# Small stream loads behind the memory weights, modulation columns loaded as rows, gate exponentials on ScalarE

**Trace summary.** How to read it: one execution, slowest core, us unless ns; L and a number is a source line. 1 busy time by engine, 2 the same in 40 slices (tenths; PEclk the granted TensorE clock), 3 DMA queues, 4 the chain that set the end, 5 groups by cost and what they waited for, 6 DMA issues and landing times. The chain is left out here.

```text
span 2537.5 us, 28697 instructions
## 1 busy us (share of the span) xinstructions
PE 2007.1 (79%) x10478; PEld 1078.5 (43%) x10478; DVE 1403.2 (55%) x3575; ACT 721.0 (28%) x2069; POOL 583.7 (23%) x529
## 2 busy tenths in 40 slices
PE   7998785666786767777686556669998999999998
PEld 5665343111443242343252111116875544886543
DVE  4556865678777456878557977452424422013433
ACT  1132422333353223353323333220014310004230
POOL 0001442444344324334333444410000000000000
PEclk9998898777897887888797778779999999999999
DMA  6636999999999999999999999994742242540431
GB/s 233 222 131 232 398 405 369 416 421 421 414 377 390 394 411 403 378 374 390 412 414 413 371 421 421 421 368 169 265 140 80 91 165 86 183 160 19 153 112 57
DMA packets 207464, 742.39 MB, mean 293 GB/s; under 512 B 29598, under 2 KB 69534, under 8 KB 141784
## 3 DMA queue, kind: packets, MB, share of 16 engines
q0 software_dynamic: 73728, 536.90, 52.1%
q1 hardware_dynamic: 120612, 199.73, 22.8%
q10 hardware_dynamic: 12984, 3.94, 0.7%
HBM read 739.39 MB, written 1.12 MB: 292 GB/s over the span
## 5 line engine op out<-in xcount | busy, mean ns | idle before, releaser
L2018 PE MATMUL psum<-expert_rows,coefs_on_diagonal 64*64 64x512 f32 x4096 | 654.8, 746 | 406.7 <-ACT coefs_on_diagonal L2436 406.6
L2125 DVE SCALAR_TENSOR_TENSOR expert_rows<-expert_rows,x 128x1024 f32<-128x1024 f32 x512 | 626.2, 1225 | 382.0 <-DMA expert_rows<-in_peer_uv,expert_ids 376.5
L2616 POOL DMA_INDIRECT expert_rows<-in_peer_uv,expert_ids x512 | 579.2, 1131 | 1092.4 <-PE psum L2018 834.0
L2018 PEld LDWEIGHTS psum<-expert_rows,coefs_on_diagonal 64*64 64x64 f32 x4096 | 142.7, 155 | 741.0 <-ACT coefs_on_diagonal L2436 554.5
L317 PE MATMUL psum<-xT,ring 128*128 128x256 f32 (+2 forms) x1472 | 321.3, 380 | 2.0 <-DMA ring<-in_mlstm_w_in 2.0
L2426 ACT ACTIVATE gelu_dots<-dots 128x2 f32<-128x2 f32 x256 | 52.1, 203 | 868.7 <-DVE expert_rows L2125 868.5
L317 PEld LDWEIGHTS psum<-xT,ring 128*128 128x128 f32 (+2 forms) x1472 | 268.5, 183 | 55.7 <-issue 8.8
L2436 ACT ACTIVATE coefs_on_diagonal<-ident,coefs 128x128 f32<-128x128 f32 x512 | 177.5, 394 | 8.3
L2429 ACT ACTIVATE coefs<-gelu_dots,gate_weights 128x1 f32<-128x1 f32 x512 | 123.0, 287 | 8.4
L3061 PE MATMUL psum<-ring,xT 128*128 128x512 f32 x256 | 123.4, 616 | 0.0
L1704 PE MATMUL psum<-xT,ring 128*128 128x128 f32 x512 | 77.1, 304 | 23.1 <-DMA ring<-in_peer_w_q 23.1
(11 more groups left out here) (429 smaller groups left out, 2185.7 us busy)
## 6 DMA issues: line engine op xcount, KB each, us to landing
ring<-in_w_in SPq DMA_DIRECT2D x64, 1024.0 KB, 7.5
ring<-in_w_ada SPq DMA_DIRECT2D x24, 1024.0 KB, 7.3
ring<-in_peer_w_q SPq DMA_DIRECT2D x24, 1024.0 KB, 45.0
ring<-in_mlstm_w_in SPq DMA_DIRECT2D x16, 768.0 KB, 8.4
ring<-in_rglru_w_in SPq DMA_DIRECT2D x16, 768.0 KB, 26.2
expert_rows<-in_peer_uv,expert_ids POOLq DMA_INDIRECT x512, 15.9
ring<-in_w_out_b SPq DMA_DIRECT2D x8, 1024.0 KB, 6.3
ring<-in_w_o SPq DMA_DIRECT2D x8, 1024.0 KB, 6.2
```

The source lines that it names most:

```text
L2018: last = pe.matmul(psum[64 * half:64 * half + 64, 2 * t + m, :], diag[tokens, n % DIAGS, tokens], rows[tokens, at_, D + half * 512:D + (ha ...
L2125: dve.scalar_tensor_tensor(out=rows[:, at_, 0:D], in0=rows[:, at_, 0:D], scalar=1.0, in1=x[:, n // TILE % NT, :], op0=ALU.mult, op1=ALU.mu ...
L2616: pool_.indirect_dma_start(out=rows[:, n % ROWS, :], out_offset=None, in_=table, in_offset=bass.IndirectOffsetOnAxis(ap=ids[:, at_:at_ + 1 ...
```

**Starting point.**

| what | value |
|---|---|
| median of 3 runs | 2539.35 us (2535.18 to 2540.19) |
| the profiled execution: time, span | 2539.3 us, 2537.5 us |
| first and last gather issued | 230.06 us, 1677.0 us |
| PE, DVE, ACT, POOL busy | 79%, 55%, 28%, 23% |
| gathers (queue q0): bytes, share of 16 engines | 536.90 MB, 52.1% |
| hardware queue q1: packets, bytes, share | 120612, 199.73 MB, 22.8% |
| fullest slices of the stream | 421 GB/s |

**Task.**

```
def cross_attention(xq, mem, w_kv):
    kv = mem @ w_kv                                  # keys and values of the memory
    ...
def peer_ffn(x, w_q, subkeys, u_tab, v_tab):         # for blocks of 128 tokens
    q = (xb @ w_q).reshape(n, 8, 2, 128)
    s = einsum('nhpc,pkc->nhpk', q, subkeys);  sv, si = top_k(s, 16)
    cand = sv[:, :, 0, :, None] + sv[:, :, 1, None, :]
    fv, fi = top_k(cand.reshape(n, 8, 256), 16)
    eid = ...                                        # from si and fi
    gw = softmax(fv, axis=-1)
    act = gelu(einsum('nhkd,nd->nhk', u_tab[eid], xb))
    return einsum('nhk,nhkd->nd', gw * act, v_tab[eid])
def hybrid_layer(x, mod, norm_g, ...):               # mod = silu(c) @ w_ada + b_ada
    shift, scale, gate = split(mod, 3)
    h = rms_norm(x, norm_g) * (1 + scale) + shift
    ...
```

**Patch.** The small loads (normalization rows, gate matrices, modulation) that were issued ahead of the memory's key weights (`rk`) are issued ahead of the first mixer query weights (`rxq[0]`), that is, after the memory's key and value weights. The modulation columns of the first attention layer were three DMAs of 1,024 four-byte elements each. They become three DMAs of 8 rows of 512 bytes, three transposes on TensorE and one copy on VectorE. In each chunk's gates, ScalarE makes `exp(score - max)` and its sum from the scores, one instruction for each head; the range reduction, the two squarings, the product and the sum go.

```diff
+    def load_mod_rows(eng, dst):
+        eng.wait_ge(mod_stored.sem, 16)
+        for i, src in enumerate((a["norm_g_2"][0], a["mod_scratch"][0][0:D], a["mod_scratch"][0][D:2 * D])):
+            eng.dma_start(dst[:, i * P:(i + 1) * P], src.rearrange("(k p) -> k p", p=P)).then_inc(mod_cols_in.sem, 16)
...
+        mod_rows = norm_rows[64:64 + KD, 0:3 * P]
...
             load_rows(sp, 0)
             gate_matrices(sp, 0)
-            load_mod_cols(sp, 0)
-        rk.small_loads = first_small
+            load_mod_rows(sp, mod_rows)
+        rxq[0].small_loads = first_small
...
-            return {"ranked": 4 * hc, "routed": 6 * hc + 10, "reduced": 6 * hc + 12, "exped": 6 * hc + 16,
-                    "weighed": 6 * hc + 18}
+            return {"ranked": 4 * hc, "routed": 6 * hc + 10, "reduced": 6 * hc + 11, "exped": 6 * hc + 15,
+                    "weighed": 6 * hc + 16}
...
+                yield 3 * TILE + 12
+                pe.wait_ge(mod_cols_in.sem, 16 * 3)
+                out = take(("cols",))
+                for i in range(3):
+                    last = pe.transpose(out[:, i * KD:(i + 1) * KD], mod_rows[:, i * P:(i + 1) * P],
+                                        ident[64:64 + KD, 64:64 + KD])
+                made(last, ("cols",))
...
-                v(dve.tensor_tensor(ge[:, 0:hc, :], bv[:, 0:hc, :], bv[:, 0:hc, 0:1].to_broadcast([P, hc, K]),
-                                    ALU.subtract))
-                yield
-                exp_reduce_negative(dve, v, ge[:, 0:hc, :], gkf[:, 0:hc, :], gki[:, 0:hc, :]).then_inc(gates_reduced.sem, 1)
+                dve.tensor_scalar(gneg[:, 0:hc], bv[:, 0:hc, 0], -1.0, None, ALU.mult).then_inc(gates_reduced.sem, 1)
...
-                v(dve.tensor_tensor(ge[:, 0:hc, :], ge[:, 0:hc, :], gki[:, 0:hc, :].bitcast(F32), ALU.mult))
-                v(dve.tensor_reduce(gsum[:, 0:hc, 0], ge[:, 0:hc, :], AX.X, ALU.add))
-                yield
...
                 yield 3 * TILE + 16
+                freed(dve.tensor_copy(mod_cols[:, 0, :, :], ready(("cols",))[:, 0:3 * KD].rearrange("p (i k) -> p i k", i=3)),
+                      ("cols",))
+                signal, count = read_at_bank[("cols",)]
+                dve.wait_ge(signal.sem, count)
                 mod_gains(dve, 0)
...
-                exp_rest(act, c_, ge[:, 0:hc, :]).then_inc(gates_exped.sem, 1)
+                for i in range(hc):
+                    ins = act.activation(ge[:, i, :], bv[:, i, :], ACT.Exp, bias=gneg[:, i:i + 1],
+                                         accum_out=gsum[:, i, :])
+                ins.then_inc(gates_exped.sem, 1)
```

More of the change, by code:

```diff
@@ L1458, in middle @@
         ge = sb([P, HC, K], name="gate_exp")
-        gkf, gki = sb([P, HC, K], name="gate_turns"), sb([P, HC, K], I32, name="gate_power")
+        gneg = sb([P, HC], name="gate_max_negative")
         gsum = sb([P, HC, 1], name="gate_sum")
@@ L1561, in middle @@
             order += spread(2 * t + 2) + mine[:turned] + spread(2 * t + 3) + mine[turned:]
-        last_tile = [("hT", half) for half in range(2)] + [("flip", h, part) for h in range(DA_H) for part in range(2)]
+        last_tile = [("cols",)] + [("hT", half) for half in range(2)] + [("flip", h, part) for h in range(DA_H) for part in range(2)]
         homes.update({name: (0, 1, 4, 5, 6)[u % 5] for u, name in enumerate(last_tile)})
```

**Outcome.** Change in run time: -0.38%.

| | before | after |
|---|---|---|
| median, 12 runs each | 2539.96 us | 2530.91 us |
| range | 2535.18 to 2542.55 | 2526.16 to 2537.09 |
| ratio, 95% interval | | 0.9962 (0.9954 to 0.9971) |
| the profiled execution: span | 2537.5 us | 2529.8 us |
| VectorE busy, instructions | 1403.2 us, 3575 | 1382.3 us, 3443 |

By the ratio the change saves 0.38%, 9.7 us (7.4 to 11.7). The forecast of 2532 us lies 1.1 us above the measured median; it stood for a saving of 7 us.

A forecast was written before the change was run, and what follows sets the result against it. The prediction took the stream to be bound by its 16 full DMA engines, so other engines' waits cost only the DMA idle time they leave. Its terms, 3.5 + 1.5 + 2 = 7 us saved, gave 2532 us, range 2527 to 2538.5.

The forecast's parts named there:

- the idle DMA at the end of that gap: At the memory's key weights, GpSimd 23.75 us without a gather: DMA idle only at the end, 3.5 us lost.
- the 3,072 packets of four bytes: Modulation loads: while issued, DMA moved 400 GB/s against 421, at most 1.9 us in 38 us; counted 1.5 us.
- the removal of the wait: TensorE at slot 58: key weights issued tens of microseconds earlier, so its wait goes; 3.5 us of idle DMA saved.
- the step that missed: Gates, turn to the last tile: seven fewer VectorE operations a chunk, VectorE 95% busy, 3.6 us lost; 2 us back.
- The rival: Turn to last tile: VectorE waits for TensorE's turned columns, some 10 us more dry, about 2545 us; chance of slower 0.07.

**Why the prediction came close, and which step missed.**

The change saves 9.7 us of 2540 (ratio 0.9962, 0.9954 to 0.9971). About half comes from the loads and half from the gates: the two changes of the loads alone take 0.9982 of the time, the gates alone 0.9983, and the product is 0.9965.

**What bounds the stream.** The prediction held that the DMA engines bound the stream of gathers, so that only their idle time and the cost of packets count. At the memory's weights the traces bear this out: before, TensorE stood 21.0 us without the key weights and GpSimd issued no gather for 23.75 us, and yet the loads' part of the gain is 4.6 us (1.8 to 7.4). In that gap the DMA's share was still 1.03 from 400 to 420 us; it fell to 0.40 and 0.73 only from 424 to 432 us.

**The loads.** Predicted were 3.5 us for the idle DMA at the end of that gap and 1.5 us for the 3,072 packets of four bytes, 5 us together; measured were 4.6. The size of the second term has support in the trace: with the loads moved but still made of four-byte packets, the DMA moved 412 GB/s where it moved 418 with rows, at the same full share, in 120 us behind them, which is 1.7 us. The Trainium skill, in "DMA: Bandwidth & Descriptors", section Specifications, puts the smallest transfer for full rate at 512 bytes, and the change's rows are of just that size. The trace agrees in direction: 412 GB/s with the four-byte packets, 418 without. But the prediction read its 1.5 us off the wrong stretch. It put the 400 GB/s of the 38 us in which these loads are issued down to their packets; with the loads made rows and nothing else changed, the DMA moved 400 GB/s in the same 38 us. The columns landed 54 to 58 us after their issue, and where their packets moved, from 400 to 420 us, the rate was 384 GB/s, and 412 with rows, though the other traffic there differed too. That this term came out near is in part luck.

The prediction gave the removal of the wait to both parts of the change. In fact the rows alone are enough: at their old place they let the queue go at 356 us, TensorE no longer waits for the key weights (0.8 us is left, at the value weights), and that kernel also takes 0.9982 of the time. The new place adds nothing to it that could be measured. With the place changed alone the kernel saved 2.0 us (a loss of 0.3 to a gain of 4.3), so no time measured the 3.5 us by itself.

**The gates: the step that missed.** The prediction gave the gates 2 us, for seven short VectorE operations saved in each chunk, at the turn to the last tile, where VectorE was 95% busy. Alone the gates save 4.3 us (2.0 to 6.9), so the term was about half, though the interval just reaches it. The cause it named does not carry the gain. With all of the change but two idle steps put back into each chunk, so that it had its old number of pieces, the kernel saved only 2.5 us (0.5 to 4.8) for 9.7 (7.4 to 11.7), two intervals that lie apart, though it ran none of the removed operations. With the removed operations run again on spare tiles inside the new pieces, it still saved 6.3 us (4.1 to 8.6). So the main cause of the gates' gain is that a chunk has fewer pieces. The prediction had the line with the new numbers of pieces before it and passed it over. The operations may add up to 3.3 us on the new pieces (9.7 less 6.3, but the two intervals overlap), and nothing that could be seen on the old ones (ratio 0.9992 with them run again, 0.9990 without).

How fewer pieces act is in part argued. The schedule deals pieces to slots by how many are left; before, it put three into each of slots 395 to 400, on top of the layer norm's work there, and after, two. Four slots there take 14.5 us for 17.8. Whether the gain is made at this place is not shown: from 1410 to 1440 us the DMA idles 5.4 us before the change and 2.4 after, but 4.5 with the gates changed alone, which has the same pieces there.

**The total.** The loads came out at 4.6 us for 5, the gates at 4.3 for 2, and all of it at 9.7 for 7. The saving forecast was 2.7 us short, and that 2532 us still lies only 1.1 us from the measured median is luck: the base that it started from lies 0.6 us below the later median of the kernel before, the median after lies 0.6 us above what the ratio gives, and the forecast was rounded down by 0.35 us.

**The rival.** A wait of VectorE for TensorE's turned columns at the turn, with 10 us lost, did not come: VectorE's only wait between 1400 and 1450 us after the change is 1.8 us, for ScalarE's root of the RMS norm.

**What stays open.** With the gates alone the idle DMA at the turn fell by 0.9 us (5.4 to 4.5) where 4.3 us were saved; the rest was not located. The same planning loop also takes slots 11 to 16 and 267 to 272 from three pieces to two, and no run took these places apart. The size of the pieces' part is open as well: 7.2 us without the old operations (9.7 less 2.5), 4.3 us with them (ratios 0.9975 and 0.9992), but 1.8 us beside the kernel with the loads changed and the gates untouched (0.9975 and 0.9982). The traces, one for each kernel, differ from each other by a microsecond or two at several places of the stream.

**What to carry to other kernels.**

Where work is dealt out to slots in counted pieces, an edit that drops a step moves everything behind it: read the new plan slot by slot before costing the operations, and compare it where other work is pinned. A wait on a stream that is full of transfers in flight can cost far less than its length: here the DMA idled 3.5 us of a gap of 23.75, and all of the loads' change saved 4.6 us. To learn what a load costs the DMA, look where its packets move, not where it is issued. Small loads of single elements ahead of a large one on the same queue cost the large one's start, and turning them into rows can be enough without moving them.

**What the runs showed of the hardware that was not expected.**

A load of 8 rows of 512 bytes held SyncE's queue 15.6 us, as long as the load of 1,024 four-byte elements in its place (15.5 us). Both stood right behind the gate matrices' loads; that they waited for these to drain is the likely reason, not a measured one. Only the two loads behind them showed the difference, 1.1 us for 38.1. The columns' packets moved late: the loads landed 54 to 58 us after their issue, and from 400 to 420 us, over 60 us after the first was issued, the rate was 384 GB/s where it was 412 with rows, at a DMA share of 1.03 in both. So in these traces the time of an issue told mostly of what was ahead of it on the queue, and a full DMA share did not mean a full rate.
